# A fused two-block transformer kernel: half of the output projection moved between the latent attention's steps, and the residual with it

## The chip, the cores and the metric

The kernel runs on one core of a Trainium2 chip. Its time is that of one launch on the device in microseconds. Engines: TensorE (PE) multiplies, VectorE (DVE) and ScalarE (ACT) do element-wise work, GpSimd (POOL) has a small part, and SyncE (SP) issues most transfers.

## What is computed

512 tokens of width 1024 pass through two transformer blocks. The change lies in the first, between its two attentions and its MLP:

```python
q = ...; k = ...                                # latent attention: 8 heads, 96 columns of q and k
o_mla = mla_attention(q, k, v)                  # 512 x 512, causal by chunks of 64
o_ca = chunk_attention(cq, ck, cv, rel_bias[l]) # 512 x 512, 8 heads
mixed = jnp.dot(jnp.concatenate([o_mla, o_ca], axis=-1), w_out[l])   # w_out is 1024 x 1024
x = x + g_a[:, None, :] * mixed                 # g_a comes from the conditioning vector c
h = modulate(rmsnorm(x, g_mlp_norm[l]), sh_m, sc_m)
...                                             # MLP, then the second block with 32 experts
```

Rows 0 to 511 of `w_out` meet the latent attention's columns, rows 512 to 1023 the chunked attention's.

## The kernel before

Tokens are four row tiles (t = 0 to 3) of 128. Large products are made of three matmuls of 128x128 by 128x512 each: both operands are split into a high part in a shorter format and a low rest, and high x high, high x low and low x high are summed in a bank of PSUM (`three`, L1587 to L1591). The high part of a weight chunk is copied by ScalarE (`top`, L1080), the rest is a difference that VectorE makes (`low`, L2185); each chunk of 1024x512 is split in two halves (h = 0 and 1) over its rows, of 128x2048 in SBUF. The high halves of the output projection lie at two places that are used in turn, the chunks themselves in a ring of four slots that SyncE fills in a fixed order (`load`, `used`).

The order of the work is written out by hand, once for every engine: each engine's program runs in its own order and waits for the others at semaphores. Every product has a bank of PSUM from a list (`order`); it waits until the bank's last content is taken (`acquire`, `taken`) and is published when full.

The chunked attention (kind 0) runs first, then 16 groups of transposes give the latent attention's queries and keys in columns (`mT`), then the latent attention (kind 1) runs. Both are loops of 32 steps and a few more, s = 8 t + head. In step s of the latent attention

- TensorE: scores S(s) (L1653), transposes of the probabilities of step s-2 (L1570), probabilities times values of step s-3 (L1671); every eighth step four transposes of a row tile's outputs, `oT`.
- VectorE: masks a corner, takes the row maximum (L2261) and scales it; every eighth step divides the outputs by the sums and makes the low rest of `oT`.
- ScalarE: the exponential of step s (L1108), then the copy of the transposes of step s-2 (L1125); every eighth step the high part of `oT`.

A function `while_attending` or `while_chunked` on each engine adds other work behind a step. Before, ScalarE and VectorE split the chunked attention's outputs (`hT_top`, `hT_low`, columns 4 to 7) in steps 8 to 13 of the latent attention and the first chunk of `w_out` in steps 18 to 21. Behind the latent attention TensorE runs `project` for both chunks (n = 0 and 1): half 0 for four row tiles, then half 1, 192 matmuls in all. VectorE multiplies each finished bank by the gate and adds it to x (`residual`), and the norm ahead of the MLP takes a row tile when both chunks are in.

SyncE loads the chunks of `w_out` and two rows of bias for the gates behind the wait for the last transpose of the keys.

## Time and profile before

| | us |
|---|---|
| median of 3 runs (2323.07 to 2325.13) | 2323.9 |
| the profiled execution | 2325.12 |
| its span | 2323.2 |
| TensorE busy | 2209.8 (95%) |
| VectorE busy | 1824.6 (79%) |
| ScalarE busy | 1453.0 (63%) |

The busy shares are means over stages with different limits. The attentions lie in the first sixth of the span: the latent attention from about 250 to 325 us, the output projection to 372 us. A matmul's duration in the profile includes its way through the array, so that durations overlap; the distance between starts says what a stream of them costs. The granted clock is given as a share of 2.4 GHz: 0.50 is the lower level, 1.2 GHz, and values between come from stretches with both.

### The profile page before, as it was taken

The numbers are of one execution on the slowest core, as the hardware profiler recorded it, in microseconds if no ns is written. First come the engines' busy times: TensorE is split into PE (matmuls) and PEld (weight loads), VectorE is DVE, ScalarE is ACT, GpSimd is POOL, SyncE is SP. The second block draws the span as 40 slices with busy tenths as digits, with TensorE's granted clock in tenths as the row PEclk, the third lists the DMA queues.
The fourth block names the chain that finished last, engine by engine and source line by source line (L and its number), as shares of the span: only waits on it lengthen the run. The fifth ranks groups of instructions, "written<-read, shape, count | busy, mean of one in ns | idle before, by whom it ended". The sixth has DMA issues, their size and how long they took to land.

```text
span 2323.2 us, 31132 instructions
## 1 busy us (share of the span) xinstructions
PE 2209.8 (95%) x10321; PEld 1801.8 (78%) x10321; DVE 1824.6 (79%) x1869; ACT 1453.0 (63%) x1697; POOL 392.4 (17%) x310
## 2 busy tenths in 40 slices
PE   5998898999999998897999999999999999999998
PEld 3875676888888887665788888888888888888866
DVE  7878545555733584857999999999999999999964
ACT  4255534333522443525788888888888888888863
POOL 1000000000000000001333233233233333323310
PEclk8999788999999999998999999999999999999999
DMA  9440303223121220144999999999999999999960
GB/s 344 157 157 1 127 1 109 93 89 109 64 100 56 106 102 35 46 145 174 389 390 384 396 386 382 400 380 392 393 390 378 400 383 385 396 380 387 378 230 37
DMA packets 185161, 560.40 MB, mean 241 GB/s; under 512 B 12991, under 2 KB 37474, under 8 KB 185093
## 3 DMA queue, kind: packets, MB, share of 16 engines
q1 hardware_dynamic: 172325, 523.64, 58.8%
q0 software_dynamic: 12768, 35.86, 6.0%
q8 instruction: 43, 0.70, 0.1%
q14 instruction: 25, 0.20, 0.0%
HBM read 543.18 MB, written 26.23 MB: 245 GB/s over the span
## 4 chain that ended last, share of the span: by engine, by line
PE 86%; DVE 8%; ACT 3%; issue 2%; DMA 1%; SPq 1%; DVEq 0%; ACTq 0%; POOLq 0%
PE bank L1994 12%; PE bank L1996 12%; PE bank L2000 12%; PE bank L1589 6%; PE bank L1590 6%; PE bank L1591 6%; PE bank L1570 4%; PE bank L1987 4%; PE bank L1989 4%; PE bank L1988 4%; PE bank L1803 3%; PE bank L1804 3%; PE bank L1802 3%; PE bank L1671 2%; PE bank L1653 1%
## 5 line engine op out<-in xcount | busy, mean ns | idle before, releaser
L2757 DVE TENSOR_TENSOR w_lo<-stage,w_hi 128x2048 fp32r<-128x2048 f32 x396 | 903.1, 2346 | 17.9 <-ACT w_hi L1375 17.7
L1375 ACT ACTIVATE w_hi<-stage 128x2048 fp32r<-128x2048 f32 x396 | 732.9, 1911 | 6.3 <-DMA stage<-in_w_up_gate 5.2
L1994 PE MATMUL bank<-w_hi,xeT_hi 128*128 128x512 f32 x792 | 248.2, 395 | 5.3 <-ACT bank L1382 3.8
L1996 PE MATMUL bank<-w_hi,xeT_lo 128*128 128x512 f32 x792 | 245.6, 391 | 0.0
L2000 PE MATMUL bank<-w_lo,xeT_hi 128*128 128x512 f32 x792 | 213.1, 391 | 0.0
L971 POOL PARTITION_BROADCAST bias_all<-bias_raw x134 | 206.2, 1606 | 5.5 <-DMA bias_raw<-in_b_up_gate 3.2
L1591 PE MATMUL bank<-half_top,hT_low 128*128 128x512 f32 (+1 forms) x480 | 188.0, 392 | 0.0
L2000 PEld LDWEIGHTS bank<-w_lo,xeT_hi 128*128 128x128 f32 x792 | 149.2, 188 | 31.8
L1996 PEld LDWEIGHTS bank<-w_hi,xeT_lo 128*128 128x128 f32 x792 | 149.5, 189 | 31.4
L1994 PEld LDWEIGHTS bank<-w_hi,xeT_hi 128*128 128x128 f32 x792 | 146.6, 189 | 34.7 <-issue 4.0
L1589 PE MATMUL bank<-half_top,hT_top 128*128 128x512 f32 (+1 forms) x416 | 163.2, 392 | 5.0 <-DVE ring_low L2185 2.2
L1590 PE MATMUL bank<-ring_low,hT_top 128*128 128x512 f32 (+1 forms) x416 | 162.3, 390 | 0.0
L2185 DVE TENSOR_TENSOR ring_low<-ring,half_top 128x2048 fp32r<-128x2048 f32 (+2 forms) x28 | 61.0, 2185 | 110.3 <-ACT half_top L1080 110.3
L1080 ACT ACTIVATE half_top<-ring 128x2048 fp32r<-128x2048 f32 (+2 forms) x28 | 51.0, 1828 | 134.3 <-PE bank L1591 130.8
L1802 PE MATMUL bank<-hT_hi,up_hi 128*128 128x512 f32 x344 | 133.8, 389 | 0.0
L1803 PE MATMUL bank<-hT_lo,up_hi 128*128 128x512 f32 x344 | 133.8, 389 | 0.0
L1804 PE MATMUL bank<-hT_hi,up_lo 128*128 128x512 f32 x344 | 133.8, 389 | 0.0
L1382 ACT ACTIVATE bank<-bias_all 128x512 f32<-128x512 f32 x134 | 80.1, 605 | 81.6 <-POOL bias_all L971 72.8
L947 POOL DMA_INDIRECT rows<-hn_rows,idx_in x35 | 45.8, 1307 | 493.1 <-PE bank L1570 485.6
L1994 PE MATMUL bank<-w_hi,eaT_hi 128*128 128x512 f32 x396 | 125.8, 399 | 0.9 <-DVE eaT_lo L2828 0.9
L1996 PE MATMUL bank<-w_hi,eaT_lo 128*128 128x512 f32 x396 | 122.9, 392 | 0.0
L918 POOL MEMSET sbkz<- 64x2048 f32 x2 | 3.6, 1804 | 696.7 <-PE bank L1591 696.7
(493 smaller groups left out, 4449.4 us busy)
## 6 DMA issues: line engine op xcount, KB each, us to landing
stage<-in_w_up_gate SPq DMA_DIRECT2D x264, 1024.0 KB, 13.7
stage<-in_w_down SPq DMA_DIRECT2D x132, 1024.0 KB, 15.0
ring<-in_w_ada SPq DMA_DIRECT2D x12, 2048.0 KB, 9.4
ring<-in_w_up SPq DMA_DIRECT2D x22, 1024.0 KB, 7.7
ring<-in_w_in SPq DMA_DIRECT2D x10, 2048.0 KB, 7.8
ring<-in_w_out SPq DMA_DIRECT2D x4, 2048.0 KB, 11.2
ring<-in_w_down SPq DMA_DIRECT2D x4, 2048.0 KB, 7.9
stage<-in_w_ple_gate SPq DMA_DIRECT2D x4, 1024.0 KB, 16.9
```

The lines of the kernel that those rows point to most:

```text
L971: nc.gpsimd.partition_broadcast(bias_all[b % 2][:, :], bias_raw[b // 2][:, b % 2 * CW:(b % 2 + 1) * CW]).then_inc(s_bc[b // 2], 1)
L1375: fn(w_hi[top_of(h)][:, :], src[:, :], ACT.Copy).then_inc(s_hi, 1)
L1589: mm(b, hi, wh, start=first, stop=False)
L1590: mm(b, hi, wl, start=False, stop=False)
L1591: return mm(b, lo, wh, start=False, stop=last)
L1802: mm(b[:, :], wh, hTs[0][:, k, :], start=k == 0, stop=False)
L1803: mm(b[:, :], wh, hTs[1][:, k, :], start=False, stop=False)
L1804: ins = mm(b[:, :], wl, hTs[0][:, k, :], start=False, stop=k == KT - 1)
L1994: mm(bank[b][:, :], hi[:, k0 + k, :], wh[:, k, at_[b]:at_[b] + CW], start=first and k == 0, stop=False, skip_group_check=banks[0] < 4)
L1996: mm(bank[b][:, :], lo[:, k0 + k, :], wh[:, k, at_[b]:at_[b] + CW], start=False, stop=False, skip_group_check=banks[0] < 4)
L2000: ins = mm(bank[b][:, :], hi[:, k0 + k, :], wl[:, k, at_[b]:at_[b] + CW], start=False, stop=False, skip_group_check=banks[0] < 4)
L2757: tt(w_lo[h][:, :], stage[h][:, :], w_hi[top_of(h)][:, :].bitcast(FP), ALU.subtract).then_inc(s_lo, 1)
```

## The change

The output projection's half 1 (the rows of `w_out` that meet the chunked attention's columns) is multiplied on TensorE behind steps 4, 6, 8, 10, 12 (n = 0, t = 0 to 3; n = 1, t = 0), 16, 18 and 20 (n = 1, t = 1 to 3) of the latent attention, 12 matmuls each, into bank 7. VectorE multiplies each by the gate and adds it to x one step later. Behind the attention half 0 alone remains, 8 products of 12 matmuls, with the residual as before.

What these need moves ahead: the loads of `w_out` follow the earlier chunks at once; the rows of bias wait for the queries' transposes in place of the keys'; the high parts of both chunks' halves 1 are made on ScalarE in steps 20 and 23 of the chunked attention, those of halves 0 in steps 13 and 24 of the latent one; the low parts on VectorE in step 36 of the chunked attention and in steps 2, 15 and 26 of the latent one; the split of the chunked attention's outputs from step 35 of the chunked attention on, the last difference in step 0 of the latent one; the additions of the bias to the gates in steps 3 and 23.

```diff
--- before.py
+++ after.py
@@ -232,6 +232,7 @@
     xn3 = [at(R + o * KB, [P, D], name=f"xn3_{i}") for i, o in enumerate((70, 74, 60, 64))]
     grow_f = at(R + 56 * KB, [P, D], name="grow_f")
     pp = at(R + 32 * KB, [P, NT, D], name="pp")
+    tmpw = at(R + 8 * KB, [P, CW], name="tmpw")
     tmpx = at(R + 54 * KB, [P, CW], name="tmpx")
     zero = at(R + 62 * KB, [P, D], name="zero")
 
@@ -387,7 +388,9 @@
         if label[0] not in ("win", "wout", "down", "win2", "wout2"):
             continue
         stage_ = "win2 late" if label[0] == "win2" and label[1] >= 3 else label[0]
-        for h in range(2):
+        if label == ("wout", 1):
+            continue
+        for label, h in ([(("wout", n), 1 - h) for h in range(2) for n in range(2)] if label[0] == "wout" else [(label, h) for h in range(2)]):
             spots = TOP_AT[stage_]
             mine = len([l for l in half_no if (("win2 late" if l[0][0] == "win2" and l[0][1] >= 3 else l[0][0]) == stage_)])
             o = spots[mine % len(spots)]
@@ -395,7 +398,7 @@
             half_top[label, h] = tops.setdefault(o, None) or tops.update({o: at(o, [P, KT // 2 * CW], FR, name="half_top")}) or tops[o]
             top_user[label, h] = last_at.get(o)
             last_at[o] = (label, h)
-            if h == 0 or label[0] == "down" and label[2] < 2:
+            if h == 0 and label[0] != "wout" or label[0] == "down" and label[2] < 2:
                 reads += 1
                 read_no[label, h] = reads
 
@@ -424,6 +427,7 @@
         order.append((label, b))
 
 
+    BACK = {s: ("wout back", i // NT, i % NT) for i, s in enumerate((4, 6, 8, 10, 12, 16, 18, 20))}
     LAG = {0: 2, 1: 2, 2: 3}
     PV_LAG = {0: 3, 1: 3, 2: 5}
     OT_LAG = {k: n + 3 for k, n in PV_LAG.items()}
@@ -442,6 +446,8 @@
                 product(("oT", kind, (s - OT_LAG[kind]) // H - 1), 7)
             if kind == 0 and s in SUMMED:
                 product(SUMMED[s], 6 + s % 2)
+            if kind == 1 and s in BACK:
+                product(BACK[s], 7)
 
     def norm_order(nz):
         for t in range(NT):
@@ -686,6 +692,8 @@
 
         if (label, h) in read_no:
             eng.wait_ge(s_read, read_no[label, h])
+        elif label[0] == "wout" and h:
+            full(eng, ("wout back", label[1], NT - 1))
         elif label[0] == "down":
             full(eng, ("down", label[1], NT - 1))
         else:
@@ -765,7 +773,7 @@
                     sp.wait_ge(s_part, PARTS.index(chunks[i][0][1]) + 1)
                     return
                 if (chunks[i][0], 1) in half_no:
-                    half_left(sp, chunks[i][0], 1)
+                    half_left(sp, chunks[i][0], 0 if chunks[i][0][0] == "wout" else 1)
                     return
                 full(sp, last_product(chunks[i][0]))
 
@@ -784,14 +792,14 @@
             load(3)
             for t in range(NT):
                 sp.dma_start(x[:, t, :], v["x"][0, t * P:(t + 1) * P, :]).then_inc(s_x[t], 16)
-            for i in range(RING_D, number[("wout", 0)]):
+            for i in range(RING_D, number[("up", 0)]):
                 load(i)
 
-            full(sp, ("mT", 1, H - 1))
+            full(sp, ("mT", 0, H - 1))
             for n, c in enumerate((2, 5)):
                 src = v["b_ada"][0, c * D:(c + 1) * D]
                 sp.dma_start(gbias[:, n, :], row_bcast(src, D)).then_inc(s_gb, 16)
-            for i in range(number[("wout", 0)], number[("win2", 0)]):
+            for i in range(number[("up", 0)], number[("win2", 0)]):
                 load(i)
             for i in range(number[("win2", 0)], number[("win2", 3)]):
                 load(i)
@@ -1209,9 +1217,18 @@
                         mod_columns(c)
                     else:
                         copy_out((gate_a if c < 6 else gate_m)[:, c % 2 * CW:(c % 2 + 1) * CW], ("ada", c))
+                if s in (20, 23):
+                    if s == 20:
+                        act_e.wait_ge(s_part, len(PARTS))
+                    top(("wout", (s - 20) // 3), 1)
                 if s == 26:
                     roots(3)
                     roots(4)
+                if s >= 35:
+                    t = s - 35
+                    taken(act_e, ("oT", 0, t))
+                    cols_t = slice(t * P, (t + 1) * P)
+                    fn(hT_top[1][:, 4:8, cols_t], hT[:, 4:8, cols_t], ACT.Copy).then_inc(s_ohi, 1)
 
             mod_columns(6)
             attention(0, PR1, PT1, while_chunked)
@@ -1219,15 +1236,10 @@
                 copy_out(mT[0][:, h, :], ("mT", 0, h), lambda b: b[0:QK, :], vec[0:QK, VMQ:VMQ + 1])
             def while_attending(s):
 
-                if 8 <= s < 12:
-                    cols_t = slice((s - 8) * P, (s - 7) * P)
-                    fn(hT_top[1][:, 4:8, cols_t], hT[:, 4:8, cols_t], ACT.Copy).then_inc(s_ohi, 1)
-                if s in (18, 20):
-                    top(("wout", 0), (s - 18) // 2)
-
-            act_e.wait_ge(s_part, len(PARTS))
+                if s in (13, 24):
+                    top(("wout", (s - 13) // 11), 0)
+
             attention(1, PR1, PT1, while_attending)
-            top(("wout", 1), 0, 1)
 
             def up_hi(c, gv):
 
@@ -1771,13 +1783,31 @@
             for qk in range(2):
                 for h in range(H):
                     taken(pe, ("mT", qk, h))
+            def out_half(n, h, t, label):
+
+                pe.wait_ge(s_low, half_no[("wout", n), h] + 1)
+                _, wl, wh, kn, wide = half_cols(("wout", n), h)
+                b = acquire(label)
+                for k in range(kn):
+                    kk = h * kn + k
+                    ins = three(b[:, :], of(hT_top[1])(kk, t), of(hT_low)(kk, t), wh[:, k * wide:(k + 1) * wide],
+                                wl[:, k * wide:(k + 1) * wide], k == 0, k == kn - 1)
+                publish(ins, label)
+
+            def while_attending(s):
+
+                if s in BACK:
+                    _, n, t = BACK[s]
+                    pe.wait_ge(s_olo, t + 1)
+                    out_half(n, 1, t, BACK[s])
+
             attention(1, lambda h, t: mT[0][:, h, t * P:(t + 1) * P], lambda h, n: mT[1][:, h, 0:n],
-                      lambda h, j: kv[:, j, h, 0:HD], PR1, PT1, o1)
-            pe.wait_ge(s_olo, NT)
+                      lambda h, j: kv[:, j, h, 0:HD], PR1, PT1, o1, while_attending)
             for t in range(NT):
                 taken(pe, ("oT", 1, t))
             for n in range(2):
-                project(("wout", n), lambda t: ("wout", n, t), of(hT_top[1]), of(hT_low))
+                for t in range(NT):
+                    out_half(n, 0, t, ("wout", n, t))
             norm(1)
 
             b = acquire(("up", 0, 0, 0))
@@ -2477,6 +2507,12 @@
                     else:
                         ins.then_inc(s_nrm, 1)
 
+                if s == 36:
+                    low(("wout", 0), 1)
+                if s >= 37:
+                    for t in ((0, 1) if s == 37 else (2,)):
+                        out_low(0, t)
+
             attention(0, PR1, PT1, oc, while_chunked)
             for h in range(H):
                 label = ("mT", 1, h)
@@ -2484,18 +2520,29 @@
                 take(ts(mT[1][:, h, :], b[0:QK, :], vec[0:QK, VMK:VMK + 1], None, ALU.mult), label)
             def while_attending(s):
 
-                if 10 <= s < 14:
-                    out_low(0, s - 10)
-                if s in (19, 21):
-                    low(("wout", 0), (s - 19) // 2)
+                if s == 0:
+                    out_low(0, 3)
+                if s == 2:
+                    low(("wout", 1), 1)
+                if s == 3:
+                    dve.wait_ge(s_gb, 32)
+                    for c in (4, 5, 10, 11):
+                        taken(dve, ("ada", c))
+                    link(tt(gate_a[:, :], gate_a[:, :], gbias[:, 0, :], ALU.add))
+                if s == 23:
+                    link(tt(gate_m[:, :], gate_m[:, :], gbias[:, 1, :], ALU.add))
+                if s - 1 in BACK:
+                    label = _, n, t = BACK[s - 1]
+                    b = full(dve, label)
+                    xs = x[:, t, n * CW:(n + 1) * CW]
+                    take(tt(tmpw[:, :], b[:, :], gate_a[:, n * CW:(n + 1) * CW], ALU.mult), label)
+                    taken(dve, label)
+                    link(tt(xs, xs, tmpw[:, :], ALU.add))
+                if s in (15, 26):
+                    low(("wout", (s - 15) // 11), 0)
 
             attention(1, PR1, PT1, o1, while_attending)
 
-            dve.wait_ge(s_gb, 32)
-            for c in (4, 5, 10, 11):
-                taken(dve, ("ada", c))
-            link(tt(gate_a[:, :], gate_a[:, :], gbias[:, 0, :], ALU.add))
-            link(tt(gate_m[:, :], gate_m[:, :], gbias[:, 1, :], ALU.add))
             for c in ADAT:
                 taken(dve, ("adaT", c))
             link(tt(mod[:, 24:40], mod[:, 24:40], vec[:, VBA + 24:VBA + 40], ALU.add))
@@ -2522,7 +2569,7 @@
                             link(ins)
 
             dve.nop().then_inc(s_xr, NT)
-            residual("wout", gate_a, (lambda: low(("wout", 1), 0), lambda: low(("wout", 1), 1)))
+            residual("wout", gate_a)
             norm(1)
             def up_lo(c, gv):
```

## Rows read from the trace of the kernel before

**Rows 1.** TensorE's timeline, latent attention: start us, us, engine, line, operation, out<-in, xcount
```profile
249.76 0.91 PE L1653 MATMUL bank<-mkT,mqT 96*128 96x128 f32 x6 [2.68 <-DVE mkT L2484]
...
254.72 0.74 PE L1653 MATMUL bank<-mkT,mqT 96*128 96x128 f32 x2
...
269.21 1.17 PE L1653 MATMUL bank<-mkT,mqT 96*128 96x256 f32 x2
...
271.34 1.17 PE L1653 MATMUL bank<-mkT,mqT 96*128 96x256 f32 x2
...
275.94 0.86 PE L1653 MATMUL bank<-mkT,mqT 96*128 96x384 f32 x2
...
278.23 0.86 PE L1653 MATMUL bank<-mkT,mqT 96*128 96x384 f32 x2
...
281.26 0.66 PE L1671 MATMUL bank<-kv,probsT 128*128 128x64 f32 x4 [0.52 <-ACT probsT L1125]
281.75 0.86 PE L1653 MATMUL bank<-mkT,mqT 96*128 96x384 f32 x2
...
283.40 0.86 PE L1653 MATMUL bank<-mkT,mqT 96*128 96x384 f32 x2
...
296.65 1.08 PE L1653 MATMUL bank<-mkT,mqT 96*128 96x512 f32 x2
...
308.36 1.08 PE L1653 MATMUL bank<-mkT,mqT 96*128 96x512 f32 x2
...
310.55 1.08 PE L1653 MATMUL bank<-mkT,mqT 96*128 96x512 f32 x2
...
313.44 1.02 PE L1653 MATMUL bank<-mkT,mqT 96*128 96x512 f32 x2
```

**Rows 2.** windows of 2 us: per engine busy us, then clock, DMA share, GB/s
```profile
252.00:254.00 2.00, 1.62 (x8) 1.29 (x8) 0.95 (x5) 1.59 (x8) 0.00 (x0) 0.50 1.00 374
...
274.00:276.00 2.00, 2.00 (x12) 1.71 (x10) 0.79 (x2) 0.98 (x4) 0.00 (x0) 0.63 0.00 0
...
288.00:290.00 2.00, 1.06 (x6) 1.07 (x6) 0.62 (x2) 2.00 (x4) 0.00 (x0) 0.78 0.00 0
...
330.00:332.00 2.00, 2.00 (x10) 1.65 (x9) 0.00 (x0) 0.00 (x0) 0.00 (x0) 0.98 0.00 0
```

**Rows 3.** TensorE's timeline, output projection (start us, us, ...)
```profile
326.83 0.63 PE L1590 MATMUL bank<-ring_low,hT_top 128*128 128x512 f32 x1
...
329.39 0.63 PE L1590 MATMUL bank<-ring_low,hT_top 128*128 128x512 f32 x1
...
330.42 0.39 PE L1590 MATMUL bank<-ring_low,hT_top 128*128 128x512 f32 x1
...
344.70 0.39 PE L1590 MATMUL bank<-ring_low,hT_top 128*128 128x512 f32 x1
```

**Rows 4.** VectorE's timeline, latent attention (start us, us, ...)
```profile
244.06 5.36 DVE L2484 TENSOR_SCALAR mkT<-bank,vec 96x512 f32<-96x512 f32 x8 [5.01 <-PE bank L1570]
250.31 0.11 DVE L2260 MEMSET bank<- 64x64 f32 x1 [0.89 <-PE bank L1653]
...
265.77 0.69 DVE L2193 TENSOR_TENSOR hT_low<-hT,hT_top 128x512 fp32r<-128x512 f32 x1 [0.15 <-DVE o L2281]
...
284.45 2.29 DVE L2185 TENSOR_TENSOR ring_low<-ring,half_top 128x2048 fp32r<-128x2048 f32 x1 [0.42 <-ACT half_top L1080]
...
325.82 1.22 DVE L2497 TENSOR_TENSOR gate_a<-gate_a,gbias 128x1024 f32<-128x1024 f32 x1
```

**Rows 5.** ScalarE's timeline: chunked attention first, then latent attention
```profile
204.67 0.62 ACT L1103 ACTIVATE probs<-probs,soft 128x384 f32<-128x384 f32 x1 [1.18 <-DVE soft L2257]
...
211.44 0.72 ACT L1103 ACTIVATE probs<-probs,soft 128x512 f32<-128x512 f32 x1 [1.14 <-DVE soft L2257]
...
280.17 0.67 ACT L1108 ACTIVATE probs<-bank,soft,hs 128x384 f32<-128x384 f32 x1 [1.20 <-DVE soft L2262]
...
282.51 1.91 ACT L1080 ACTIVATE half_top<-ring 128x2048 fp32r<-128x2048 f32 x1
```

## The prediction

> **What bounds the kernel now.** I read TensorE's timeline of the latent attention first, step by step, then the granted clock in stretches of 2 us over the same time, then the timelines of VectorE and ScalarE beside it. The latent attention is 32 steps (8 heads for each of four row tiles, t = 0 to 3), and TensorE goes through it in a fixed order: at step s it multiplies scores S(s), transposes T(s-2), multiplies PV(s-3). The reader is to see two things in [rows 1]. First, from step 0 (249.76) to step 16 (275.94) the clock is at its lower level, 1.2 GHz (0.50 in [rows 2]), and TensorE is the bound: step 13 takes 271.34 - 269.21 = 2.13 us with no wait in it. Second, from step 16 on the clock is mostly full and a loop through three engines sets the pace. The scores of step 17 start at 278.23, but PV(15) starts at 281.26 with 0.52 us of waiting for probsT: VectorE takes the row's maximum, ScalarE makes the exponential (0.67 us from 280.17) and only behind it copies the earlier transpose out. From the end of a step's scores to the PV behind that copy it is 281.26 - 278.23 - 0.7 (the scores' issue, 0.86 with their tail) = 2.3 us at t = 2. The row maximum and the exponential shrink and grow with the columns, so I estimate 2.0 us at t = 1 and 2.7 us at t = 3. TensorE's own work in a step, where nothing is waited for, is 283.40 - 281.75 = 1.65 us at t = 2, 310.55 - 308.36 = 2.19 us at t = 3, and by half of 2.13 and a little over, 1.12 us at t = 1 at full clock (about 0.6 at t = 0). So the slack between loop and work is small: two steps of t = 3 take 313.44 - 308.36 = 5.08 us with one transposition of outputs in it, against 4.4 of work.
>
> After the attention the whole output projection runs: 192 matmuls of 512 columns. Their starts are (344.70 - 330.42)/63 = 0.227 us apart at the upper clock and (329.39 - 326.83)/6 = 0.427 at the lower one [rows 3]. TensorE is dense there, so all that leaves this stretch is gained.
>
> **What leaves the end.** Half of the projection, 96 matmuls, goes: 96 x 0.227 = **21.8 us**. The first nine or so matmuls are at the lower clock before and after, so this halves nothing. ScalarE's and VectorE's splits of the second weight chunk and the two bias additions (1.22 us each [rows 4]) also leave, but they lie beside dense matmuls now, so they give nothing back. The wait for the last output tile ahead of the first of these matmuls stays as it is, and so does the norm behind them: its tiles still come 12 matmuls apart.
>
> **What it costs ahead of the latent attention.** (a) Two ScalarE splits of 1.91 us go into steps 20 and 23 of the chunked attention. There ScalarE stands idle for 1.18 and 1.14 us ahead of the next exponential [rows 5], and the exponential is on the loop. So they cost 1.91 - 1.18 = 0.73 and 1.91 - 1.14 = 0.77: **+1.5 us**. Bounds: 0 each, if the loop's slack takes it, and 1.91 each, if nothing does. (b) Four ScalarE copies and on VectorE one split and three differences come behind step 35. VectorE is idle for 5.01 us before it copies the latent keys at 244.06, and needs 2.29 + 3 x 0.69 = 4.36 [rows 4]: cost 0, with 0.65 to spare; if the transposes come sooner, it is what is late next. The two weight loads now issue some 80 us earlier on the otherwise idle DMA queue, ahead of the bias rows, which ask for the queries' transposes alone: nothing waits for either, so 0.
>
> **What it costs within the latent attention.** Every product is 12 matmuls, 12 x 0.227 = 2.72 us at the upper clock or 5.12 at the lower, behind PV of steps 4, 6, 8, 10, 12, 16, 18 and 20. Since TensorE is in order, S(s+1) is queued behind each, and VectorE and ScalarE wait for that. VectorE adds per product a multiplication and an addition of 128x512, by the nearest row 0.69 each [rows 4].
>
> - *Steps 0 to 15.* VectorE now has a difference (0.69), a split (2.29) and a bias addition (1.22) between its first five row maxima. It starts at 250.31 [rows 4], and a maximum with what lies around it takes some 0.7 at 128 columns (0.11 to mask and, by my estimate, 0.6 for the rest). So the maximum of step 3 ends at 250.3 + 4 x 0.7 + 0.69 + 2.29 = 256.1, and PV(1), behind an exponential and a copy of some 1.0 together, at 257.1, where before step 5 already began at 254.72 [rows 1]. The first product runs from 257.1. In the old trace the dense matmuls, the second of which started at 326.83 [rows 3], had the full clock some 3.5 us later (330:332 shows 0.98 [rows 2]), so I take the rise at the end of this product, 262.1. From there, step by step with 0.6 or 1.12 us of work and the 2.0 us loop at each even step: the products of steps 6, 8, 10 and 12 start at 264.35, 269.35, 274.6 and 280.2. The split on ScalarE at step 13, with the next output copy behind it, and VectorE's split at 15 delay maxima and exponentials: S(16) starts at about 288.7 and not at 275.94, **+12.8 us** for five products (5.0 + 4 x 2.72 = 15.9 of matmuls). The clock's earlier rise pays for what VectorE's head start costs.
> - *Steps 16 to 23.* Before 296.65 - 275.94 = 20.7 us, with two pairs of splits on the loop (1.91 and 2.29 us, [rows 4, 5]) and a drop to the lower clock behind them (288:290 shows 0.78). Those go. With three products, eight steps of 1.65, one transposition and the remaining stalls (0.3 to 0.7 a pair, 2.0 where the output's difference stands ahead of the maximum) I get 24.3: **+3.6 us** for 8.2 of matmuls.
> - *Steps 24 to 31.* No product, but a bias addition on VectorE at 23, a split on ScalarE at 24 and one on VectorE at 26. Walking the loop with them (the split at 24 delays exp(25) by 1.7, the one at 26 delays max(27) by 2.3, slack takes the rest back) gives 20.7 against 313.44 - 296.65 = 16.8: **+3.9 us**. Bounds: 0, and 1.22 + 1.91 + 2.29 = 5.4.
> - VectorE's whole load in the latent attention rises by 16 x 0.69 + 2.4 + 2.3 - 2.1 = 13.7 us in a stretch that grows by 20; it doesn't become the bound. Bank 7 is free each time, since VectorE's multiplication comes one step after the product. Nor does ScalarE, which loses four copies.
>
> **Sum:** 1.5 + 12.8 + 3.6 + 3.9 - 21.8 = **0.0 us**. The profiled execution took 2325.12 (span 2323.2) and would take the same; it lies 1.2 above the median of the runs, so the forecast for the median is **2323.9 us**. A measurement of this kernel can tell about 0.2% (4.6 us) from no change.
>
> **Rivals.** *Forecast*: matmuls moved to a place where TensorE is nearly full fill only its small stalls, and the moved splits give those back. With (a) and steps 24 to 31 at their upper bounds it is 2323.9 + 2.3 + 1.5 = 2327.7, with half of the two costs gone 2323.9 - 2.7 = 2321.2.
>
> *The products soak up the stalls (faster).* For it speaks that 7 us of steps 16 to 23 are stall or lower clock now, and that each product gives the other engines 2.7 us to catch up. If the splits at 20, 23, 24 and 26 cost nothing (1.5 + 3.9 less) and the clock rises with the first product's start, as it would if TensorE's short wait didn't count (2.4 x 0.5 = 1.2 less), it is 2323.9 - 6.6 = 2317.3. Against it: the splits sat on the chain of work in the old trace.
>
> *The clock doesn't hold (slower).* Place: the steps of t = 1 between the products. From 252 to 275 TensorE was busy nearly throughout with transposes and short matmuls and stayed at 0.50 (252:254, and 274:276 in part [rows 2]), so these steps alone don't raise it, and after a stall in steps 18 and 19 it fell at once to the lower level. If it falls back between the products, each product costs 2.4 us more and the two steps around it about 1. It decides from the second product that runs at 0.427 a matmul (+5); with products 6 to 12 all so it is 4 x 2.4 + 3 = +12.6, 2336.5. Against: the products are half of TensorE's time there. [...]
>
> *The helpers' splits cost twice.* The stalls at steps 13 to 16 and 24 to 28 let the clock fall as at 288. One such stretch of 6 us costs 3, so +6 together: 2329.9.
>
> *It doesn't do what it says*: if the products waited for the low halves or for bank 7 at each step, the time would be the loop's plus the products', as in steps 4 to 20 with nothing filled: included in the upper bound.
>
> **Chances.** Forecast 0.54, soaked up 0.24, clock lost 0.10, splits cost twice 0.12. That gives faster 0.25, same 0.54, slower 0.21. The range reaches to the soaked-up case and the doubled splits and leaves most of the lost clock out: 2317 to 2330. The forecast's own range is 2321 to 2328.
>
> **What would show it.** In the new profile: first of the twelve-matmul groups at about 257, the clock at 1.00 from about 262 and never at 0.5 until the tail; S(16) near 288.7, S(24) near 313, S(31) near 334 (plus 1.5 for the chunked attention), the remaining 96 matmuls from about 348, their end within 1 us of the old one. S(31) before 330 says that the stalls were soaked up; product starts 5.12 long say that the clock was lost. What would make it wrong above all is the clock: 7 us of lower clock more or less is 3.5 us.

## The result, and the profile after

The change makes the kernel slower by about 0.3%: its time is **1.0031 of before** (95% interval 1.0023 to 1.0039), 2327.8 us in the median of 20 executions (2323.2 to 2336.4) against 2323.45 (2316.3 to 2331.75) for before on the same chips. Forecast was no change, 2323.9; the median lies within the range of 2317 to 2330, the direction was missed. The profiled execution took 2327.43 us, its span is 2325.6.

The page's head after; before, TensorE was busy for 2209.8 of 2323.2 us:

```profile
span 2325.6 us, 31206 instructions
...
PE 2202.6 (95%) x10321; PEld 1793.6 (77%) x10321; DVE 1834.3 (79%) x1885; ACT 1451.8 (62%) x1697; POOL 389.5 (17%) x310
```

TensorE's count of instructions is the same and its busy time 7.2 us less, but it is idle for 2325.6 - 2202.6 = 123.0 us where it was 113.4. Where the two differ is read from windows cut at the steps' first scores, S(0), S(16), S(24) and S(31) (called steps 0 to 15, 16 to 23 and 24 to 31 as in the forecast), and from S(31) to the MLP's first matmul, first before, then after. Columns: length, busy us of PE, PEld, DVE, ACT, POOL, granted clock, DMA share, GB/s.

```profile
249.76:275.94 26.18, 24.09 (x92) 19.44 (x93) 14.21 (x53) 14.36 (x48) 0.00 (x0) 0.54 0.75 267
275.94:296.65 20.71, 17.06 (x87) 12.80 (x86) 13.32 (x31) 12.59 (x27) 0.00 (x0) 0.84 0.00 1
296.65:313.44 16.79, 15.95 (x97) 11.33 (x97) 8.64 (x25) 9.68 (x22) 0.00 (x0) 1.00 0.00 1
313.44:395.00 81.56, 67.93 (x301) 55.92 (x300) 39.26 (x59) 28.59 (x47) 0.00 (x0) 0.85 0.17 54
```
```profile
246.09:285.03 38.94, 31.33 (x152) 24.83 (x153) 21.47 (x61) 13.84 (x45) 0.00 (x0) 0.87 0.11 36
285.03:311.50 26.47, 23.91 (x123) 18.32 (x122) 14.73 (x35) 9.19 (x25) 0.00 (x0) 0.94 0.00 1
311.50:332.37 20.87, 16.21 (x97) 11.35 (x97) 12.76 (x29) 11.25 (x23) 0.00 (x0) 1.00 0.00 1
332.37:392.50 60.13, 45.59 (x205) 36.98 (x204) 32.35 (x55) 24.59 (x45) 0.00 (x0) 0.80 0.25 79
```

TensorE's idle time (length less busy) rises from 2.1 to 7.6 us in steps 0 to 15, falls from 3.7 to 2.6 in steps 16 to 23 and rises from 0.8 to 4.7 in steps 24 to 31. So the change is paid in idle time of TensorE, among the moved products and, in steps 24 to 31, behind the last of them.

One profile of each kernel isn't enough here: the same code differs by up to 10 us from execution to execution (2332.08 less 2322.41, below). The table takes the mean of 5 profiles of before and 8 of the change.

| stage | before | change | difference | forecast |
|---|---|---|---|---|
| chunked attention, with the keys' and queries' transposes | 86.5 (84.3 to 89.5) | 86.5 (85.1 to 89.8) | 0 | +1.5 |
| steps 0 to 15 | 26.2 | 39.1 | +12.9 | +12.8 |
| steps 16 to 23 | 20.7 | 26.5 | **+5.7** | +3.6 |
| steps 24 to 31 | 16.8 | 20.9 | +4.1 | +3.9 |
| S(31) to the MLP | 81.9 | 60.0 | -21.9 | -21.8 |
| MLP and second attention | 700.0 | 702.2 | **+2.2** | 0 |
| experts | 1174.9 | 1174.6 | -0.3 | 0 |
| span | 2321.3 | 2324.05 | +2.8 | 0 |

The rows of after that answer to [rows 1] and [rows 3], from TensorE's timeline:

```profile
246.09 0.96 PE L1665 MATMUL bank<-mkT,mqT 96*128 96x128 f32 x6 [3.25 <-DVE mkT L2520]
...
252.99 0.69 PE L1683 MATMUL bank<-kv,probsT 128*128 128x64 f32 x2 [1.45 <-ACT probsT L1133]
253.44 0.77 PE L1601 MATMUL bank<-half_top,hT_top 128*128 128x512 f32 x1
...
260.16 0.48 PE L1601 MATMUL bank<-half_top,hT_top 128*128 128x512 f32 x1
...
285.03 0.86 PE L1665 MATMUL bank<-mkT,mqT 96*128 96x384 f32 x2
...
287.54 0.92 PE L1683 MATMUL bank<-kv,probsT 128*128 128x64 f32 x4 [1.42 <-ACT probsT L1133]
288.21 0.77 PE L1601 MATMUL bank<-half_top,hT_top 128*128 128x512 f32 x1
...
311.50 1.08 PE L1665 MATMUL bank<-mkT,mqT 96*128 96x512 f32 x2
...
326.35 1.10 PE L1683 MATMUL bank<-kv,probsT 128*128 128x64 f32 x8 [2.40 <-ACT probsT L1133]
...
332.37 1.02 PE L1665 MATMUL bank<-mkT,mqT 96*128 96x512 f32 x2
...
345.00 0.76 PE L1601 MATMUL bank<-half_top,hT_top 128*128 128x512 f32 x1 [1.72 <-DVE hT_low L2228]
```

The attention starts 3.67 us earlier (246.09 for 249.76), which lies within the spread of the first stage. From there the walk meets both ends to the hundredth: first product at 253.44 (257.1 - 3.67 = 253.43 forecast), S(16) at 285.03 (288.7 - 3.67 = 285.03). The two stalls to remember are 1.42 us ahead of PV(13), in step 16, and 2.40 us ahead of PV(25), in step 28. VectorE's timeline, answering to [rows 4], shows what stands on the loop at both:

```profile
285.00 0.69 DVE L2228 TENSOR_TENSOR hT_low<-bank,hT_top 128x512 fp32r<-128x512 f32 x1 [1.88 <-ACT hT_top L1149]
285.70 0.11 DVE L2290 MEMSET bank<- 64x64 f32 x1
...
286.31 0.21 DVE L2292 TENSOR_SCALAR soft<-soft,hs 128x1 f32<-128x1 f32 x1
286.44 2.28 DVE L2215 TENSOR_TENSOR ring_low<-ring,half_top 128x2048 fp32r<-128x2048 f32 x1
...
321.52 2.29 DVE L2215 TENSOR_TENSOR ring_low<-ring,half_top 128x2048 fp32r<-128x2048 f32 x1 [0.16 <-DVE o L2311]
323.81 0.11 DVE L2290 MEMSET bank<- 64x64 f32 x1
```

At 285 the first row tile's outputs' low rest waits for ScalarE (`hT_top`) and holds up the maximum behind it; at 321.5 it is the split of the last weight half, with the maximum of step 27 behind it. Windows of 2 us, answering to [rows 2], show what the first stall does to the clock:

```profile
256.00:258.00 2.00, 2.00 (x8) 1.54 (x8) 0.00 (x0) 0.00 (x0) 0.00 (x0) 0.74 0.00 0
258.00:260.00 2.00, 1.10 (x10) 0.86 (x8) 1.47 (x5) 0.71 (x3) 0.00 (x0) 1.00 0.00 0
...
286.00:288.00 2.00, 0.58 (x5) 0.47 (x4) 1.97 (x3) 0.93 (x3) 0.00 (x0) 0.94 0.00 0
288.00:290.00 2.00, 2.00 (x7) 1.68 (x7) 1.60 (x4) 0.24 (x1) 0.00 (x0) 0.50 0.00 0
290.00:292.00 2.00, 2.00 (x8) 1.57 (x7) 0.00 (x0) 0.79 (x3) 0.00 (x0) 0.70 0.00 0
...
324.00:326.00 2.00, 0.00 (x0) 0.00 (x0) 1.89 (x5) 1.06 (x3) 0.00 (x0) 1.00 0.00 0
```

The clock rises at 257.1, late in the first product, holds through the light steps between products, and falls at 287.8, behind the stall, for the product of step 16. In 324 to 326 TensorE does nothing at all, and the clock stays at 1.00.

### The profile page after: what moved, and what is told of

It is laid out like the page before. It is cut to its first block, busy times and chain, and to the rows that moved or that the text cites. A ratio compares the mean times of both kernels' runs of the same rounds, so it can differ in the third digit from the quotient of the medians.

```text
span 2325.6 us, 31206 instructions
## 1 busy us (share of the span) xinstructions
PE 2202.6 (95%) x10321; PEld 1793.6 (77%) x10321; DVE 1834.3 (79%) x1885; ACT 1451.8 (62%) x1697; POOL 389.5 (17%) x310
## 4 chain that ended last, share of the span: by engine, by line
PE 85%; DVE 8%; ACT 3%; issue 2%; DMA 1%; SPq 1%; ACTq 0%; DVEq 0%; POOLq 0%
PE bank L2024 12%; PE bank L2026 12%; PE bank L2030 12%; PE bank L1601 6%; PE bank L1602 6%; PE bank L1603 6%; PE bank L1582 4%; PE bank L2019 4%; PE bank L2018 4%; PE bank L2017 4%; PE bank L1833 3%; PE bank L1832 3%; PE bank L1834 3%; PE bank L1683 1%; PE bank L1665 1%
```

## The experiments

All kernels here compute the full result. Here theory A is: the moved helpers (splits, a difference and a bias addition) stand in VectorE's and ScalarE's order between maxima and exponentials, and their stalls, with the fall of the clock they bring, are the cost. Rival B: the products themselves cost more between light steps than behind the attention. Rival C: the loss lies outside the latent attention. The expectations, put down run by run, use the letters A and B for other pairs of theories; each says which.

**e1, the change once more**, unaltered, 10 executions beside 33 of before.

> The changed kernel once more, for a second profile beside the first and for times on the same chip as the other runs. In the first profile the dense matmuls of the output projection ended 2.6 us earlier than before (369.0 against 371.6), though the median of all runs was some 4 to 7 us later. Theory A (the clock): the region's length depends on where the clock falls; then this profile has another stretch at 0.5 between 246 and 345 us than the first one, and its out-projection ends later by about half the extra time at the lower clock; ratio 1.002 to 1.004. Theory B (a loss outside the region, in the second block or the experts): the region ends again 2 to 3 us early and the rest is again longer by 5 us.

Ratio 1.0032 [1.0016, 1.0048], median 2327.46: the loss is there again. Its own profile has a span of 2321.3 with the same stages up to the experts, and experts of 1172.3 for 1176.1. Between S(0) and the MLP the clock falls at the same places, so the further stretch at 0.5 that theory A of this run expected isn't there.

**e2, products behind the attention**, and the splits of half 0 with them; the rest as in the change. Cuts of the code are marked with dots.

```diff
-    BACK = {s: ("wout back", i // NT, i % NT) for i, s in enumerate((4, 6, 8, 10, 12, 16, 18, 20))}
+    BACK = {}
+    BEHIND_IT = [("wout back", n, t) for n in range(2) for t in range(NT)]
...
-                if s in (13, 24):
-                    top(("wout", (s - 13) // 11), 0)
...
             attention(1, PR1, PT1, while_attending)
+            top(("wout", 0), 0)
+            top(("wout", 1), 0)
...
+            for label in BEHIND_IT:
...
+                if label == ("wout back", 0, 3):
+                    low(("wout", 0), 0)
+            residual("wout", gate_a, (lambda: low(("wout", 1), 0), None))
```

> The eight products of half 1 and their residual stand behind the latent attention again, ahead of half 0; the loads, the splits of half 1 (two on ScalarE in the chunked attention, one on VectorE at its end, one in step 2), the outputs' splits and the additions of the bias stay where the change put them. The splits of half 0 stand behind the attention too. Theory A (products within the steps are filled in nearly for their full length, and stalls at the splits of steps 13, 15, 24 and 26 cost what the old ones cost): the latent attention has no splits but one left, so it takes some 7 us less than in the kernel before, the chunked one 1.5 more; the kernel is 4 to 6 us faster than before. Theory B (it is the moved helpers that cost): as slow as the change, ratio 1.002 to 1.004. If the clock at 1.2 GHz of the latent attention's first steps rules, it stays at 0.5 until about 275 here.

Ratio 1.0007 [0.9998, 1.0016], median 2323.99. The gain expected over before didn't come: steps 0 to 15 take 28.9 (split and difference still in their first steps), 16 to 23 take 15.5, 24 to 31 17.5, and what lies behind 83.4. So the moved products and splits together cost the difference to the change, 2329.0 - 2323.3 = 5.7 us in means of the timed executions. Neither theory of this run's expectation came out: the kernel isn't faster than before, and not as slow as the change.

**e3, the last split out of the loop**: ScalarE's split in step 24, VectorE's in 26 and the bias addition in 23 go behind the attention.

```diff
-                if s in (13, 24):
-                    top(("wout", (s - 13) // 11), 0)
+                if s == 13:
+                    top(("wout", 0), 0)
...
             attention(1, PR1, PT1, while_attending)
+            top(("wout", 1), 0)
...
-                if s == 23:
-                    link(tt(gate_m[:, :], gate_m[:, :], gbias[:, 1, :], ALU.add))
...
-                if s in (15, 26):
-                    low(("wout", (s - 15) // 11), 0)
+                if s == 15:
+                    low(("wout", 0), 0)
...
+            low(("wout", 1), 0)
+            link(tt(gate_m[:, :], gate_m[:, :], gbias[:, 1, :], ALU.add))
```

> The change with the splits of half 0 of the second weight chunk (ScalarE at step 24, VectorE at step 26) and the addition of the bias to gate_m (step 23) behind the latent attention, beside dense matmuls. By the term of the prediction steps 24 to 31 cost 3.9 us for these: then steps 24 to 31 take about 17 us in place of 20.9 and the kernel is 3 to 4 us faster than the change, within 0.2% of before. If slack takes them (the faster rival), nothing changes.

Ratio 0.9998 [0.9985, 1.0011]. Steps 24 to 31 take 329.17 - 311.65 = 17.52, and the stall of 2.40 us is one of 0.15:

```profile
311.65 1.08 PE L1666 MATMUL bank<-mkT,mqT 96*128 96x512 f32 x2
...
323.16 1.10 PE L1684 MATMUL bank<-kv,probsT 128*128 128x64 f32 x8 [0.15 <-ACT probsT L1133]
...
329.17 1.02 PE L1666 MATMUL bank<-mkT,mqT 96*128 96x512 f32 x2
```

The eight products are all still in the loop, and the kernel is level with before. That is the main evidence for A against B and C: this one pair of splits and the bias addition are worth 20.87 - 17.52 = 3.35 us in the profiles, and in the timed means even 2329.0 (standard error 1.6) - 2322.1 (1.0) = 6.9. Against B stands also that this kernel, with the products in the loop, is no slower than e2, with the products behind it.

**e4, and the first split eight steps later**: VectorE's split of step 2 goes to step 10, which needs it only for the fifth product. **e17** is the same code, profiled and timed once more.

```diff
-                if s == 2:
+                if s == 10:
                     low(("wout", 1), 1)
```

> As e3_late_split, and VectorE's split of half 1 of the second chunk from step 2 to step 10. By the prediction's walk the early split holds back the first product by 2.3 us at the lower clock; TensorE then starts the first product at about 251 in the first profile's count and not at 253.4; at step 10 the split falls behind a product, where VectorE has 2.7 us: 1 to 2.3 us faster than e3. If the clock rises at the same moment in both, the gain is less than 1.2.

> e4 unaltered, once more, since its interval (0.9977 to 1.0) left open whether it beats the kernel before. In e4's profile steps 16 to 23 took 24.9 us with no lower clock in them, where the change takes 26.4 with 3.4 us of it. If its gain is real, the ratio is 0.998 to 0.9995 again, and 2 to 4 us below before; if it was the draw of those executions, about 1.000.

e4: 0.9989 [0.9977, 1.0000], median 2317.8; e17: 0.9994 [0.9984, 1.0004], median 2320.6. Together the best version of the change, 9 to 10 us below it in means (2318.6 and 2320.2), but not beyond doubt faster than before. In both profiles steps 16 to 23 take 24.9; the clock doesn't fall in them, though the stall is the same (1.42 us, and 0.58 us busy in 2 us as in the change). e4's windows:

```profile
286.00:288.00 2.00, 0.58 (x6) 0.40 (x4) 1.96 (x3) 0.93 (x3) 0.00 (x0) 1.00 0.00 0
288.00:290.00 2.00, 2.00 (x11) 1.65 (x11) 1.66 (x4) 0.18 (x1) 0.00 (x0) 1.00 0.00 0
```

Steps 0 to 15 differ between the two profiles of this one code: 39.4 us in e4, 37.4 in e17. The split now in step 10 makes a second stall of 1.42 us, ahead of PV(9), in both. In e4 the clock falls behind it, from 275.0 to 278.4, over the fifth product; in e17 it stays up. So the earlier start that the expectation counted on gained nothing in e4 (39.0 in e3). e4's row and window:

```profile
274.57 0.72 PE L1684 MATMUL bank<-kv,probsT 128*128 128x64 f32 x4 [1.42 <-ACT probsT L1133]
```
```profile
276.00:278.00 2.00, 2.00 (x6) 1.57 (x5) 0.00 (x0) 0.73 (x3) 0.00 (x0) 0.50 0.00 0
```

**e5, the middle splits beside later products**, to take that stall away.

```diff
-                if s == 13:
+                if s == 16:
                     top(("wout", 0), 0)
-                if s == 10:
+                if s == 8:
                     low(("wout", 1), 1)
-                if s == 15:
+                if s == 18:
                     low(("wout", 0), 0)
```

> As e4, but each split inside the latent attention stands behind a step whose product keeps TensorE busy for 2.7 us: ScalarE's split of half 0 of the first chunk at step 16 (was 13), VectorE's at step 18 (was 15), VectorE's of half 1 of the second chunk at step 8 (was 10). In the change's profile the stalls ahead of PV(12) and PV(13) are 0.86 and 1.42 us, and the clock then lies at 0.5 from 286 to 291. Theory A (a split costs its stall and once more the lower clock that the stall brings on): both go, 2 us and 1.7 us, so 2 to 4 us faster than e4. Theory B (the loop's own length sets the pace and splits cost only what they hold back): up to 2 us faster. If splits beside products cost as much: no change.

1.0007 [0.9998, 1.0016], median 2320.96. A miss: steps 0 to 15 shrink to 36.6, but the stall stays, to the hundredth, and the clock falls again (0.57 in 286 to 288), so steps 16 to 23 take 26.8. First TensorE's row, then VectorE's:

```profile
285.81 0.71 PE L1684 MATMUL bank<-kv,probsT 128*128 128x64 f32 x4 [1.42 <-ACT probsT L1133]
```
```profile
283.28 0.69 DVE L2229 TENSOR_TENSOR hT_low<-bank,hT_top 128x512 fp32r<-128x512 f32 x1 [1.48 <-ACT hT_top L1149]
```

So the stall ahead of PV(13) isn't the splits' at 13 and 15. It is the difference of the outputs, which waits for ScalarE's copy and has the maximum of the next step behind it. e18 below, with no split in the loop, still waits 1.17 us there, and the kernel before 0.4 to 1.0 us in its five profiles.

**e6, the chunked attention's two splits elsewhere** (e5 with the splits of steps 20 and 23 in step 33 and in step 6 of the latent attention).

```diff
-                if s in (20, 23):
-                    if s == 20:
-                        act_e.wait_ge(s_part, len(PARTS))
-                    top(("wout", (s - 20) // 3), 1)
+                if s == 33:
+                    act_e.wait_ge(s_part, len(PARTS))
+                    top(("wout", 0), 1)
-                if s == 16:
-                    top(("wout", 0), 0)
+                if s in (6, 16):
+                    top(("wout", 1 - (s - 6) // 10), 1 - (s - 6) // 10)
```

> As e5, and the two ScalarE splits at steps 20 and 23 of the chunked attention go: that of the first chunk to step 33, where ScalarE has nothing to do until the last transposes, that of the second to step 6 of the latent attention, beside a product. The prediction priced the two at 0.75 us each: 1.5 us faster than e5, between 0 (slack takes them) and 3.8. Should the work now standing at the end of the chunked attention delay the keys on VectorE, up to 1.9 of it comes back.

1.0003 [0.9994, 1.0013], median 2321.97, beside 2320.96 of e5. No gain; its chunked attention took 88.5 us for 87.7, within the spread of that stage over executions (84.3 to 89.8), so the term of 1.5 us can't be measured this way.

**e7, e9, e10, e11, e15, e16: the change profiled six times more; e8, e12, e13, e14: the kernel before four times more.** They tell what belongs to the code and what to the execution.

> The change unaltered, for a third profile. The first two show the clock at 0.5 for 3.4 us between steps 14 and 18 and not again before the attention's end; the change's runs scatter over 2323 to 2339 us and lose about 1.9 us per 0.001 of mean clock. Theory A says that a slower run has a further stretch at 0.5 within steps 20 to 31, where the stall of 2.4 us behind VectorE's split at step 26 stands. If this profile has a mean clock of 0.972 or less, it shows where.

> The kernel before, for a second profile. Its first took 2325.1 us, about 2 us more than its median. By the scatter of its runs (2316 to 2328, some 1.7 us per 0.001 of mean clock) a run near or under the median has one or two stretches of 3.4 us at 0.5 fewer. This tells in which stage, and how far the first profile's end of the output projection (371.6 us) is typical.

> The change unaltered. All falls and rises of the clock in one profile lie on a grid of equal steps, whose place against the program's start differs from execution to execution; the change's three profiles happen to lie within 0.4 us of each other on it, and all take 2323 to 2328 us where the mean of 30 runs is 2329. Theory A: on another place of the grid the stalls at steps 13 to 16 and 24 to 28 make the clock fall for longer; this profile then shows 0.5 within 305 to 335 us and its output projection ends later than in the first three. Theory B: the region always takes what it took there, and the rest scatters.

> As e9_change_4, another execution: Theory A expects the region (first step of the chunked attention to first matmul of the MLP behind its first bank, 232.7 us three times so far) to differ by whole multiples of about 1.7 us from that; Theory B expects 232.7.

> As e10_change_5, another execution of the change unaltered: by theory A the region differs from 232.7 us by multiples of about 1.7, by theory B it is 232.7 again.

> The kernel before, a third execution with a profile. The two so far took 2325.1 and 2325.8 us where the mean of 54 runs is 2321.5, so both are slower than most; the region took 234.7 and 232.1 us in them. Theory A expects a typical one near 230.

> The kernel before, a fourth profile. The three so far had the clock's grid at nearly the same place (within 0.5 us) and took 2325 to 2326 us; 54 timed runs mean 2321.5. If the grid's place decides, a profile at another place has less time at the lower clock (134 us or less in all, where those have 139 to 149) and its region takes 232 us or less.

> [...]

> The change unaltered, a seventh profile. The six so far spent 121 to 137 us at the lower clock, the 30 timed runs by their mean clock some 131. A grid at a place not yet seen should show the further stretches, by theory A at the stalls behind the splits (steps 13 to 16 and 24 to 28).

> As e15_change_7, an eighth profile of the change: theory A expects the latent attention (S(0) to S(31), 86.2 to 87.2 us so far) to take 88 or more where the clock falls at the stall behind step 26.

Profiled executions (us): the change 2327.43, 2323.19 (e1), 2327.69, 2332.08, 2322.41, 2323.88, 2323.09, 2327.47; before 2325.12, 2325.78, 2325.09, 2319.65, 2320.01. Their stages made the table above. The latent attention's steps vary little within a kernel (steps 0 to 15: 38.8 to 39.5 in the change, 25.8 to 26.5 before; 16 to 23: 26.41 to 26.58 and 20.67 to 20.77), the chunked attention varies by 5 us in either kernel, the experts by 4 (1172.2 to 1176.4). Pairs whose falls of the clock ahead of the latent attention lie alike: e9 and e12, spans 2330.2 and 2323.3; e10 and e15 against e13 and e14, 2320.6 and 2321.3 against 2317.8 and 2318.2. So the change costs 2.4 to 6.9 us in profiles. The first half of the latent attention has 23.9 us at the lower clock in all five profiles of before. Theory A of these expectations, a fall of the clock around the stall behind the split of step 26, came true in none of the eight profiles of the change.

What does differ is steps 14 to 17. In five profiles of the change the clock falls behind the stall of 1.42 us ahead of PV(13), for 3.4 us. In three (e9, e10, e15) it falls one step earlier, behind a stall of 0.86 us ahead of PV(12), for 6.8 us, and then PV(13) waits only 0.19 to 0.29 us. From S(0) to S(24) these three take 65.9 to 66.1 us, the five 65.3 to 65.5. The rows and a window of e9:

```profile
288.86 0.99 PE L1683 MATMUL bank<-kv,probsT 128*128 128x64 f32 x4 [0.86 <-ACT probsT L1133]
...
291.86 1.11 PE L1683 MATMUL bank<-kv,probsT 128*128 128x64 f32 x4 [0.19 <-ACT probsT L1133]
```
```profile
290.00:292.00 2.00, 1.81 (x5) 0.69 (x4) 1.93 (x5) 0.93 (x3) 0.00 (x0) 0.50 0.00 0
```

In seven of the eight profiles of the change, in one of five of before (e8), the clock also falls near the end of the second attention, code that the change doesn't touch. Windows of 4 us, the first profile of the change, then of before:

```profile
974.00:978.00 4.00, 3.16 (x25) 3.02 (x25) 0.69 (x1) 0.60 (x1) 0.00 (x0) 0.91 0.76 290
978.00:982.00 4.00, 4.00 (x27) 3.55 (x25) 1.22 (x2) 1.79 (x3) 0.00 (x0) 0.67 0.00 0
```
```profile
978.00:982.00 4.00, 3.16 (x31) 2.86 (x31) 1.53 (x3) 1.57 (x3) 0.00 (x0) 1.00 0.24 85
```

**e18, no split and no product in the latent attention**: e2, with the split of step 2 behind it too.

```diff
-                if s == 2:
-                    low(("wout", 1), 1)
...
             dve.nop().then_inc(s_xr, NT)
+            low(("wout", 1), 1)
             for label in BEHIND_IT:
```

> As e2 (products of half 1 and both chunks' splits of half 0 behind the latent attention), and VectorE's split at step 2 behind it too: the latent attention has no split and no product left. In e2 the first 16 steps took 28.9 us against 26.2 before, which the split at step 2 explains with its 2.3: here they take 26 to 26.5, steps 16 to 23 15.5 against 20.7 and steps 24 to 31 17.5 against 16.8, so the latent attention is some 4 to 5 us shorter than before, the chunked one 0.5 to 1.2 longer. If only the splits in the loop matter and not the products' place, this kernel is as fast as e4 (2 to 4 us faster than before); if the products within the steps earn something of their own through the clock, it is slower than e4.

1.0003 [0.9991, 1.0015], median 2321.1. Steps 0 to 31 take 304.18 - 244.45 = 59.7 us for 313.44 - 249.76 = 63.7 before, yet the time is that of before. Its profile alone (span 2313.7) would have promised 7.6 us; the mean of its 12 timed executions is 2322.0. On the same chip e17, with the products in the loop, has a mean of 2320.2; the difference of 1.8 has a standard error of 1.4, so whether products in the loop earn something of their own isn't decided.

## Why the prediction was wrong

*What bounds the kernel*, and **the walk through steps 0 to 15**, were right: +12.9 for +12.8, the first product within 0.01 us, and the rise of the clock during it (257.1, forecast at its end, 258.4 in this profile's time). The products of steps 6, 8, 10 and 12 start at 260.16, 265.21, 270.70 and 276.54, forecast (less 3.67) 260.68, 265.68, 270.93 and 276.53. That S(16) fits to the hundredth is luck: the clock rises 1.3 us sooner than forecast, the products start 0.5 us early, and the stalls take it back. *What leaves the end*: -21.9 for -21.8. *Steps 24 to 31*: +4.1 for +3.9; e3 shows that the splits and the bias addition are its cause.

**The step that failed** is "Steps 16 to 23", put at 24.3 us or +3.6 with "the clock at 1.00 from about 262 and never at 0.5 until the tail". It is 26.5, +5.7, in all eight profiles of the change. What failed in it is that the clock would stay up: a stretch at 1.2 GHz lies over the product of step 16 in all eight. It is 287.8 to 291.2 in the first, behind the stall of 1.42 us ahead of PV(13); in e9, e10 and e15 it starts already behind the stall of 0.86 us ahead of PV(12) and is 6.8 us long. Where the clock stays up (e4, e17) these steps take 24.9, near the forecast; 26.5 - 24.9 = 1.6 us is what the fall costs there; the other 0.6 (24.9 for 24.3) is a walk a little too short. I had the stall itself in the walk ("2.0 where the output's difference stands ahead of the maximum"), but not its effect on the clock. As to what holds the stall up, the forecast named the splits at 13 and 15 as well; e5 shows the output's difference alone to be enough.

**The rival "the helpers' splits cost twice"** had two such falls at +3 each. The first is there, at 1.6 us in e4's comparison. The second isn't: 2.40 us of stall, with 2 us of an empty TensorE at 324 to 326, left the clock at 1.00 in all eight. So its 2329.9, the nearest of all to the timed mean of 2329.0, would have been right by luck. "The clock doesn't hold" is refuted for the change: products 2 to 5 run at the upper clock (twelve matmuls from 265.21 to S(9) at 268.05, 2.84 us), light steps between them at 1.00; e4's fifth product shows that a stall there can lose it. The Trainium skill (TensorE: Matmul & The Clock Gate, "HAM oscillation — how this bites in real kernels") tells of bursts that lose the upper clock each time, with waits of some 3 to 5 us for a transfer between them. No wait between the moved products is that long here (1.42 us at most), so they don't test it; TensorE's wait of 3.25 us ahead of S(0) is followed by a fall at 246.8, which agrees. "Soaked up" is refuted by the idle time, which grew.

**A term put at nothing**: stages behind the change were taken to keep their length. The MLP and second attention grow by 2.2 us in the mean. They spend 32.3 us at the lower clock where it was 27.9; half of the difference of 4.4 is 2.2. The fall near 978 is about half of this: the eight profiles with it (seven of the change, e8 of before) have 701.9 to 702.7 us there, the five without 698.6 to 700.8, and within the change e15, without it, has 700.8. Why the change meets it nearly always is open. The +1.5 in the chunked attention was too small to be found in the means (0); between the like pairs named above it is +0.5 to +1.0, within its bounds.

**The base**: the sum was made against one execution of 2325.1, which lies above the means of the timed executions of before (2322.9 of the 20 in the result, 2322.2 of the 33 beside e1 to e4). A sum of 0.0 from it hid nothing, but no term stood for spreads of 5 to 10 us between executions of one code. Two slips of addition change nothing: a product of 5.12 us from 257.1 ends at 262.2 and not at 262.1, and the rivals' chances give 0.24 for faster and 0.22 for slower.

*What adds up*: 0 + 12.9 + 5.7 + 4.1 - 21.9 + 2.2 - 0.3 = +2.7 us in the profiles. The timed executions say +6.1 in the result (2329.0 less 2322.9, 20 each) and +6.8 beside e1 (2329.0 less 2322.2). **So some 3.4 to 4.1 us are in no stage of the table.** The mean clocks tell what they are. The change's 30 timed executions have a mean of 0.9719, so of some 2327 us 2 x (1 - 0.9719) x 2327 = 130.8 us were at the lower clock; its eight profiled ones had 124.4 in the mean, 6.4 us less, worth 3.2 us, and their times are 3.1 us lower. So the profiles drew the change's better executions, and the rest is time at the lower clock. In which stage it lies stays open. e3 gives a hint: without the splits and the addition of steps 23 to 26 the timed means fall by 6.9 us, of which 3.35 stand in the profiles; its mean clock of 0.9734 means 123.4 us at the lower clock, 7.4 less than the change's, worth 3.7 us. It fits a clock that falls behind that stall in some of the timed executions. But no profile shows such a fall, and the time at the lower clock varies from 12 to 22 us between profiles of the change in the experts alone, so this is argued and not shown.

With eight and five profiles, whose times scatter with standard errors of 1.2 and 1.4 us, the table's +2.8 is itself uncertain by some 1.8. The means of the steps of the latent attention are much surer, since these vary by less than 0.8 us.

## What to carry to other kernels

Matmuls moved into a loop of several engines pay for themselves only as far as that loop has empty time on TensorE; here 21.8 us of them cost 22.7 inside (12.9 + 5.7 + 4.1). Of these, 3.35 us by the profiles were small helpers (two splits and a bias addition) that went along and stood between a maximum and its exponential. Keep helpers out of such a loop's order, or a few steps ahead of need, and look at what lies ahead of each maximum at the row tiles' boundaries (e3, e4: level with before or a little better, with all products in the loop). Where the clock moves, take several profiles and many timed executions before a difference of 0.3% is believed: e18's profile was 2321.3 - 2313.7 = 7.6 us better than the mean of before's, and its time was the same.

## What was not expected of the hardware

- The same code is 5 to 10 us longer or shorter by where the clock's falls and rises happen to lie: the profiles of the change with the shortest and the longest span (2320.6 and 2330.2) spent 118.9 and 136.6 us at the lower clock, and half of the difference is some 9 us. The stretch at 1.2 GHz around step 16 was 3.4 us long in five profiles of the change and 6.8 in three.
- Equal stalls don't bring equal falls: 1.42 us ahead of PV(13) was followed by one in five profiles of the change and in e3, e5 and e6, by none in e4 and e17; 1.42 us ahead of PV(9) by one in e4 and none in e17, which are the same code; 0.86 us ahead of PV(12) by one in e9, e10 and e15 alone; 2.40 us ahead of PV(25) by none in eight. In every profile the falls and rises lie on the grid that e9's expectation tells of, at a place that differs from execution to execution. That fits the unequal falls, but no run could set the place at will, so it isn't shown to be the reason.
- Before, the clock rose from 0.50 to 1.00 in the transposes ahead of the latent attention, with nothing but transposes on TensorE from 237.67 on. The Trainium skill (TensorE: Matmul & The Clock Gate, "Part 4: PE-mode transpose") states, from one kernel, that the upper clock doesn't engage for transposes of this kind; this trace disagrees. The stretch in TensorE's timeline, and the windows:

```profile
238.57 3.60 PE L1570 MATMUL bank<-cona,mq 128*96 128x128 f32 x19
```
```profile
238.00:240.00 2.00, 2.00 (x11) 1.90 (x10) 0.98 (x3) 0.93 (x2) 0.00 (x0) 0.50 0.00 0
240.00:242.00 2.00, 2.00 (x14) 1.90 (x13) 0.00 (x0) 1.66 (x4) 0.00 (x0) 0.66 0.00 0
242.00:244.00 2.00, 2.00 (x21) 2.00 (x20) 0.00 (x0) 2.00 (x5) 0.00 (x0) 1.00 0.03 8
```
